# A second weight slot for the merged stage's modulation chunks, bias rows asked for first, gate rows finished on VectorE

## The chip, the cores and the metric

The kernel runs on one core of one Trainium2 chip. The metric is the device time of one execution in microseconds (us). TensorE multiplies, VectorE and ScalarE do elementwise work, GpSimd does some of it and the indirect transfers, and SyncE issues nearly all other transfers. In the profile these are PE (PEld for its weight loads), DVE, ACT, POOL and SP; "SPq" stands for an instruction of SyncE's queue that issues a transfer.

## The reference

The reference is a diffusion backbone of two layers over 256 context tokens and 512 latent tokens, width 1024. Cut to what matters here:

```python
s_l, s_c = silu(c), silu(c_ctx)
for i in range(2):
    m_l = split((s_l @ w_mod[i] + b_mod[i]), 6)      # and m_c from s_c
    h = modulate(rms_norm(x, g_pre_mix[i]), m[0], m[1])
    proj = h @ w_in[i]
    y = concat(attention(proj), rwkv7(proj), neighbourhood(proj)) @ w_out[i]
    x = x + m[2] * rms_norm(y, g_post_mix[i])
    h = modulate(rms_norm(x, g_pre_ffn[i]), m[3], m[4])
    x = x + m[5] * rms_norm(ec_moe(h), g_post_ffn[i])  # 16 experts, top-k tokens per expert
```

The change concerns the first line of the loop: six sections of 1024 columns, for two conditions (latent and context), as two rows of 6144 numbers. The kernel computes them in twelve chunks of 512 columns, `(silu @ w_mod[:, chunk] + b_mod[chunk])`, and multiplies some sections by a norm's gain row on the way, so that the other stages load finished rows.

## The kernel before

One loop runs over the two layers. In a layer the stages follow one another, each a block in which every engine has its own list of instructions; a block ends when all five engines have come to its end. The stages are: `projection`, attention, `rwkv_gates`, the chunked RWKV scan, `mix_route` (output projection, two norms, the router and the top-k choice), `experts`, and `ffn_out` (the last norm and residual).

The class `Modulation` computes a chunk in steps, each on one engine, tied by semaphores. `load` (L156) fetches the chunk's weights, 2 MB, into one of `slots` slots. `load_rows` (L163, L166) fetches its bias and gain rows. `multiply` (L180) makes 8 products on TensorE, each of two passes, into four quarters of PSUM. `keep` (L199) copies them to SBUF on ScalarE. `join` (L190) adds the quarters by a product with a constant, and then adds the bias by a second product (L192), for which it first waits for the rows. A chunk without gain is then copied out on ScalarE (`evict`, L206). One with gain is multiplied on VectorE (`scale`, L214), or copied out and multiplied on GpSimd (`fold`, L221). `store` (L172) writes the row to DRAM. All engines work their lists in order, so a waiting `join` holds whatever stands behind it on TensorE.

The chunks are spread over four places. The first four of layer 0 run ahead of the loop. Chunks 4 to 9 run in `rwkv_gates`, with three weight slots; there TensorE's list alternates `multiply` and `join` for chunks 2 to 5 of the stage, and ends with the bonus products (L1086). Chunks 10 and 11 run in `mix_route` behind the router, with one weight slot: SyncE loads chunk 11 when chunk 10's product is done (`m.load(sync, 1, layer)` behind the two layer branches). TensorE multiplies and joins both chunks before it transposes the lists of chosen tokens (L1901) that VectorE's top-k made. VectorE copies them to `tokens` and `weight`, and the stage ends. In `mix_route` the bodies for the two layers are written out one behind the other, each under a branch: in the first layer each engine runs the long first body and skips the second. Chunks 0 to 3 of the next layer run in `ffn_out` of the first layer. There SyncE asks for the six tiles of the summed expert output, then two gate rows, then the eight bias and gain rows; ScalarE squares the six tiles (L2452) with the `keep` and `evict` of the chunks between them, and the root behind the sixth square releases VectorE's main loop (L2497, L2491).

In `projection` each of the six token tiles is scaled (L301) and shifted (L304) on VectorE, then turned on TensorE (L619) and multiplied.

Of the kernel before, what the change touches and what calls it, by code (L numbers as in the profile page):

```python
# [23 lines left out]
ALU = mybir.AluOpType  # L24
# [3 lines left out]
P = 128  # L28
# [84 lines left out]
class Modulation:  # L113
# [5 lines left out]
    def __init__(self, g, name, chunks, slots, rows=2, pooled=False):  # L119
        self.g, self.name, self.chunks, self.slots, self.rows, self.pooled = g, name, chunks, slots, rows, pooled  # L120
        self.w_loaded = [g.sem(f"{name}_w_loaded{s}") for s in range(slots)]
        self.b_loaded = [g.sem(f"{name}_b_loaded{s}") for s in range(rows)]
        self.product, self.kept, self.joined, self.evicted, self.gained = (
            g.sem(f"{name}_{n}") for n in ("product", "kept", "joined", "evicted", "gained"))
        self.stored = [g.sem(f"{name}_stored{s}") for s in range(rows)]

    def buffers(self, a, w, part, ps, sps):
        self.w, self.part, self.ps, self.sps, self.banks = w, part, ps, sps, len(ps)
        self.bias = a.sb(f"{self.name}_bias", [1, self.rows, MOD_W])
# [10 lines left out]
    def wait_read(self, eng, k):  # L140

        if self.pooled:
            eng.wait_ge(self.evicted, k + 1)
        else:
            self.wait_row(eng, k)

    def wait_row(self, eng, k):

        n = sum(self.has_gain(i) == self.has_gain(k) for i in range(k + 1))
        eng.wait_ge(self.gained if self.has_gain(k) else self.evicted, n)  # L150
# [8 lines left out]
    def load_rows(self, sync, k, layer):  # L159
# [3 lines left out]
        sync.dma_start(self.bias[:, b, :], at(g.b_mod, layer)[c * MOD_W:(c + 1) * MOD_W].unsqueeze(0)  # L163
# [20 lines left out]
    def join(self, pe, k):  # L184
        b = k % self.rows
        pe.wait_ge(self.kept, k + 1)
        pe.wait_ge(self.b_loaded[b], 32 * (k // self.rows + 1))
        if k >= self.banks:
            self.wait_read(pe, k - self.banks)
        pe.matmul(self.sps[k % self.banks], self.g.cst[:, O_SEL:O_SEL + 2], self.part[:, k % 2, :],  # L190
                  start=True, stop=False)
        pe.matmul(self.sps[k % self.banks], self.g.cst[0:1, O_HB:O_HB + 2], self.bias[:, b, :],  # L192
                  start=False, stop=True).then_inc(self.joined, 1)
# [22 lines left out]

    def fold(self, pool, k):
        b = k % self.rows
        pool.wait_ge(self.evicted, k + 1)
        pool.wait_ge(self.b_loaded[b], 32 * (k // self.rows + 1))  # L220
        pool.tensor_tensor(self.row[:, b, :], self.row[:, b, :], self.gain[:, b, :], ALU.mult).then_inc(self.gained, 1)  # L221
# [55 lines left out]
class PreNorm:  # L277
# [179 lines left out]
def projection(nc, g, j, layer):  # L457
# [11 lines left out]
    with ExitStack() as stack:  # L469
# [37 lines left out]
        with nc.Block(no_gpsimd_drain=True) as block:  # L507
# [99 lines left out]
            def _(pool):  # L607
# [2114 lines left out]
```

## Time and profile before

| | us |
|---|---|
| median of 3 runs (lowest, highest) | 2941.09 (2934.48, 2947.53) |
| the profiled execution | 2941.01 |
| its span from the first to the last instruction | 2939.3 |
| PE busy | 2483.4 (84%) |
| DVE busy | 1887.6 (64%) |
| ACT busy | 1348.1 (46%) |
| POOL busy | 378.6 (13%) |

The profiler records each instruction's engine, start and duration. The timeline lists them in order of time; in brackets stands how long the engine had been idle before, and what released it ("issue" where the profile shows no releaser). Starts are in us from the start of the span. The mean granted TensorE clock of the execution is 0.916 of full speed.

### The profile page before, as it was taken

How to read it: one execution, taken by the hardware profiler on the slowest of the kernel's cores; microseconds unless marked ns; L12 is line 12 of the kernel's file. 1: busy time of each engine (PE TensorE's matmuls, PEld its weight loads, DVE VectorE, ACT ScalarE, POOL GpSimd, SP SyncE). 2: the span in 40 equal slices, each digit the busy share in tenths (PEclk: the TensorE clock that was granted, in tenths of full speed). 3: DMA queues.
4: the chain of work that ended last, by engine and by line, in shares of the span. 5: the costliest groups of instructions: out<-in, count | busy, mean ns of one | idle time of the engine just before them, and what ended most of it. 6: DMA issues, size and time to landing. Idle time of an engine off the chain costs nothing. (4 is left out here: it accounts for less than half of the span.)

```text
span 2939.3 us, 55579 instructions
## 1 busy us (share of the span) xinstructions
PE 2483.4 (84%) x23222; PEld 1897.5 (65%) x23222; DVE 1887.6 (64%) x2298; ACT 1348.1 (46%) x1549; POOL 378.6 (13%) x348
## 2 busy tenths in 40 slices
PE   3998878787677999999947997888867599999994
PEld 1998654586544777777617995637755377777772
DVE  2343664554655999999824336645655599989995
ACT  2212544232325777777622115533313367777773
POOL 0011000343001111111000010004420011111100
PEclk8999997899787999999978999988978699999997
DMA  8110004001356999999943100050014699999993
GB/s 288 59 51 26 1 1 148 32 4 66 144 197 217 377 384 383 384 379 381 349 171 119 58 14 20 1 177 4 4 65 184 249 371 378 379 379 384 383 372 135
DMA packets 129916, 567.37 MB, mean 193 GB/s; under 512 B 12152, under 2 KB 35448, under 8 KB 80240
## 3 DMA queue, kind: packets, MB, share of 16 engines
q1 hardware_dynamic: 122528, 539.02, 48.0%
q0 software_dynamic: 7168, 25.17, 3.7%
q8 instruction: 168, 2.75, 0.4%
q14 instruction: 52, 0.43, 0.0%
HBM read 534.69 MB, written 32.60 MB: 193 GB/s over the span
## 5 line engine op out<-in xcount | busy, mean ns | idle before, releaser
L2239 ACT ACTIVATE ff_w_hi<-ff_w_raw 128x2048 fp32r<-128x2048 f32 x376 | 720.3, 1917 | 314.6 <-PE ex_gp L2163 128.5
L2286 DVE TENSOR_TENSOR ff_w_lo<-ff_w_raw,ff_w_hi 128x2048 fp32r<-128x2048 f32 x376 | 835.5, 2284 | 16.5 <-ACT ff_w_hi L2239 16.5
L2157 PE MATMUL ex_up<-ff_w_hi,ex_xe_hi 128*96 128x512 f32 x512 | 205.4, 401 | 5.9 <-ACT ff_w_hi L2239 5.9
L2157 PE MATMUL ex_gp<-ff_w_hi,ex_xe_hi 128*96 128x512 f32 x512 | 205.7, 402 | 3.3 <-DVE ex_xe_lo L2341 3.3
L2308 POOL DMA_INDIRECT summed<-xs,ex_sent x32 | 88.1, 2752 | 919.3 <-ACT xs L2253 460.5
L2157 PE MATMUL ex_yp<-ff_w_hi,ex_hidT_hi 128*96 128x512 f32 x512 | 202.7, 396 | 3.7 <-DVE ex_hidT_lo L2341 3.7
L2158 PE MATMUL ex_up<-ff_w_hi,ex_xe_lo 128*96 128x512 f32 x512 | 203.9, 398 | 0.0
L2158 PE MATMUL ex_gp<-ff_w_hi,ex_xe_lo 128*96 128x512 f32 x512 | 203.7, 398 | 0.0
L2158 PE MATMUL ex_yp<-ff_w_hi,ex_hidT_lo 128*96 128x512 f32 x512 | 203.3, 397 | 0.0
L635 PE MATMUL pj_ps<-pj_w_hi,pj_hT_hi 128*128 128x256 f32 (+1 forms) x576 | 163.5, 284 | 3.4 <-DVE pj_w_lo L561 3.4
L635 PE MATMUL pj_ps<-pj_w_lo,pj_hT_hi 128*128 128x256 f32 (+1 forms) x576 | 162.4, 282 | 0.0
L635 PE MATMUL pj_ps<-pj_w_hi,pj_hT_lo 128*128 128x256 f32 (+1 forms) x576 | 162.4, 282 | 0.0
L2163 PE MATMUL ex_up<-ff_w_lo,ex_xe_hi 128*96 128x512 f32 x512 | 141.5, 398 | 0.0
L2163 PE MATMUL ex_gp<-ff_w_lo,ex_xe_hi 128*96 128x512 f32 x512 | 140.8, 397 | 0.0
L748 PE MATMUL at_pt_ps<-cst,at_e 128*128 128x128 f32 x624 | 108.0, 294 | 38.6 <-ACT at_pT L806 19.8
L2163 PE MATMUL ex_yp<-ff_w_lo,ex_hidT_hi 128*96 128x512 f32 x512 | 140.5, 396 | 0.0
L1327 DVE TENSOR_TENSOR fm<-fm,rc_ps 128x512 f32<-128x512 f32 (+1 forms) x120 | 74.4, 633 | 102.7 <-PE rc_ps L1453 102.1
L635 PE MATMUL pj_ps<-pj_hT_hi,pj_w_hi 128*128 128x384 f32 x352 | 117.6, 334 | 0.0
L635 PE MATMUL pj_ps<-pj_hT_lo,pj_w_hi 128*128 128x384 f32 x352 | 117.6, 334 | 0.0
L635 PE MATMUL pj_ps<-pj_hT_hi,pj_w_lo 128*128 128x384 f32 x352 | 117.6, 334 | 0.0
L838 DVE TENSOR_REDUCE at_mx<-at_sc_ps 128x1 f32<-128x768 f32 (+1 forms) x88 | 71.0, 807 | 72.3 <-PE at_sc_ps L735 72.3
L748 PEld LDWEIGHTS at_pt_ps<-cst,at_e 128*128 128x128 f32 x624 | 68.2, 144 | 72.9 <-issue 34.3
(358 smaller groups left out, 5288.5 us busy)
## 6 DMA issues: line engine op xcount, KB each, us to landing
ff_w_raw<-w_e_gate SPq DMA_DIRECT2D x128, 1024.0 KB, 6.7
ff_w_raw<-w_e_up SPq DMA_DIRECT2D x128, 1024.0 KB, 10.2
ff_w_raw<-w_e_down SPq DMA_DIRECT2D x128, 1024.0 KB, 8.2
pj_w<-w_in SPq DMA_DIRECT2D x20, 1024.0 KB, 5.5
rk_pmh<-w_mod SPq DMA_DIRECT2D x8, 2048.0 KB
mod_w<-w_mod SPq DMA_DIRECT2D x4, 2048.0 KB, 14.9
rg_mod_w<-w_mod SPq DMA_DIRECT2D x4, 2048.0 KB
mo_w<-w_out SPq DMA_DIRECT2D x2, 4096.0 KB, 14.3
```

The costliest lines, as they stand in the source:

```text
L635: mm = pe.matmul(out, stationary, moving, start=(wk is whk and hk is hhk and k == 0), stop=(last and k == KD - 1))
L748: mm = pe.transpose(b.pt_ps[:, half, j, :], b.e[:, m % 4, kt * P:(kt + 1) * P], g.ident)
L838: link(dve.tensor_reduce(b.mx[:, m:m + 1], b.sc_ps[:, m % 2, 0:keys], AX_X, ALU.max))
L1327: dve.tensor_tensor(dst, dst, src, ALU.add).then_inc(s.inverse, 1)
L2157: pe.matmul(out[:, half, :], hi(2 * q + i), w_hi[:, i, cols], start=(q == 0 and i == 0), stop=False)
L2158: pe.matmul(out[:, half, :], lo(2 * q + i), w_hi[:, i, cols], start=False, stop=False)
L2163: mm = pe.matmul(out[:, half, :], hi(2 * q + i), w_lo[:, i, cols], start=False, stop=(q == 3 and i == 1))
L2239: act.activation(f.w_hi[:, n % HI_SLOTS, :, :], f.w_raw[:, n % RAW_SLOTS, :, :], ACT.Copy).then_inc(s.hi, 1)
L2286: eng.tensor_tensor(f.w_lo[:, n % HI_SLOTS, :, :], f.w_raw[:, n % RAW_SLOTS, :, :], f.w_hi[:, n % HI_SLOTS, :, :].bitcast(F32), ALU.subtra ...
L2308: pool.indirect_dma_start(g.summed[:, :], bass.IndirectOffsetOnAxis(sent[:, u:u + 1], 0), ye[:, u, :], None, compute_op=ALU.add).then_inc( ...
```

## The change

- `Modulation` gets `bias_by`. With `"pe"` it is as before. With `"pool"` or `"dve"` the bias row is loaded to two partitions, and `join` leaves out the bias product and no longer waits for the rows.
- `rwkv_gates` uses `bias_by="dve"`: the new `finish` adds the bias on VectorE and, where there is a gain, multiplies by it in a second instruction. `evict` of its chunks without gain is gone from ScalarE. TensorE's order becomes multiply 2, multiply 3, join 2, multiply 4, join 3, multiply 5, join 4, join 5. `finish(2)` stands ahead of the two `r.b` instructions (L1138), `finish(3)` to `finish(5)` behind them.
- `mix_route` uses `bias_by="pool"` (`fold` now adds, then multiplies, two GpSimd instructions) and two weight slots. The second slot is the memory of `hn` and `hT`, so SyncE waits for the last router product and for the last two stores of `hn`, then loads chunk 11, and only then the four expert parts that it asked for right behind the last store before.
- `ffn_out`: SyncE asks for the bias and gain rows first, then for the tiles and the gate rows. ScalarE's order of squares, keeps and evicts is changed. VectorE's `scale(2)` moves from the front of its list into the main loop.
- `projection`: the shift of the four latent tiles moves from VectorE to GpSimd.

```diff
     def join(self, pe, k):
-        b = k % self.rows
+        b, own = k % self.rows, self.bias_by == "pe"
         pe.wait_ge(self.kept, k + 1)
-        pe.wait_ge(self.b_loaded[b], 32 * (k // self.rows + 1))
+        if own:
+            pe.wait_ge(self.b_loaded[b], 32 * (k // self.rows + 1))
...
+    def finish(self, dve, k):
+        b = k % self.rows
+        row = self.row[:, b, :]
+        dve.wait_ge(self.joined, k + 1)
+        dve.wait_ge(self.b_loaded[b], 32 * (k // self.rows + 1))
+        if k >= self.rows:
+            dve.wait_ge(self.stored[b], 16 * (k // self.rows))
+        last = dve.tensor_tensor(row, self.sps[k % self.banks], self.bias[:, b, :], ALU.add)
+        last.then_inc(self.biased, 1)
+        dve.wait_ge(self.biased, k + 1)
+        if self.has_gain(k):
+            dve.scalar_tensor_tensor(row, row, float(self.chunks[k] // 2 in (1, 4)), self.gain[:, b, :],
+                                     ALU.add, ALU.mult).then_inc(self.gained, 1)
+        else:
+            dve.sem_inc(self.gained, 1)
...
     def fold(self, pool, k):
-        pool.tensor_tensor(self.row[:, b, :], self.row[:, b, :], self.gain[:, b, :], ALU.mult).then_inc(self.gained, 1)
+        pool.tensor_tensor(row, row, self.bias[:, b, :], ALU.add).then_inc(self.biased, 1)
+        pool.wait_ge(self.biased, k + 1)
+        pool.tensor_tensor(row, row, self.gain[:, b, :], ALU.mult).then_inc(self.gained, 1)
...
@@ projection
-            dve.wait_ge(self.scaled, t + 1)
-            dve.tensor_tensor(self.h[:, t, :], self.h[:, t, :], self.shift[:, int(t >= NTC), :],
-                              ALU.add).then_inc(self.shifted, 1)
+            if t < NTC:
+                dve.wait_ge(self.scaled, t + 1)
+                self.shift_by(dve, t)
+    def gpsimd(self, pool):
+        for t in range(NTC, NT):
+            pool.wait_ge(self.scaled, t + 1)
+            self.shift_by(pool, t)
...
@@ rwkv_gates, TensorE
-                for k in range(2, MOD_N):
-                    m.multiply(pe, k)
-                    m.join(pe, k)
+                m.multiply(pe, 2)
+                m.multiply(pe, 3)
+                m.join(pe, 2)
+                m.multiply(pe, 4)
+                m.join(pe, 3)
+                m.multiply(pe, 5)
+                m.join(pe, 4)
+                m.join(pe, 5)
...
@@ mix_route, SyncE
                     store(N - 1)
+                    sync.wait_ge(s.routed4, N)
+                    for i in range(2):
+                        sync.wait_ge(hn_stored[i], 16 * (N // 2))
+                    m.load(sync, 1, layer)
                     for n in range(LEAD, RAW_SLOTS):
                         sync.dma_start(f.w_raw[:, n, :, :], expert_part(g, layer, 0, n - LEAD)).then_inc(f.w_loaded[n], 16)
-                    for i in range(2):
-                        sync.wait_ge(hn_stored[i], 16 * (N // 2))
                 by_layer(sync, body)
-                m.load(sync, 1, layer)
...
@@ ffn_out, SyncE
+                with sync.If(layer < DEPTH - 1):
+                    for k in range(MOD_AHEAD):
+                        m.load_rows(sync, k, following)
                 for t in order:
                     sync.dma_start(y[:, t, :], g.summed[t * P:(t + 1) * P, :]).then_inc(y_loaded[t], 16)
...
@@ ffn_out, ScalarE
-                    for n in range(NT):
-                        if n in (1, 3, 5):
-                            m.keep(act, n // 2)
-                            if not m.has_gain(n // 2):
-                                m.evict(act, n // 2)
-                        square(n)
+                    square(0)
+                    m.keep(act, 0)
+                    square(1)
+                    square(2)
+                    m.evict(act, 0)
+                    square(3)
+                    m.keep(act, 1)
+                    square(4)
+                    square(5)
                     root()
+                    m.evict(act, 1)
+                    m.keep(act, 2)
                     m.keep(act, 3)
```

## Rows read from the trace of the kernel before

**Rows 1.** The page, 40 slices of the span: bytes moved per time.

```profile
GB/s 288 59 51 26 1 1 148 32 4 66 144 197 217 377 384 383 384 379 381 349 171 119 58 14 20 1 177 4 4 65 184 249 371 378 379 379 384 383 372 135
```

**Rows 2.** Timeline of the first layer's merged stage: start, us, instruction [idle before <-releaser].

```profile
851.42 0.36 SPq L1801 DMA_DIRECT2D normed<-rt_hn  x1
...
865.93 1.91 PE L180 MATMUL mo_ps<-xs,silu 128*32 128x512 f32 x2 [4.51 <-issue]
871.58 3.64 PE L180 MATMUL mo_ps<-xs,silu 128*32 128x512 f32 x14 [3.74 <-issue]
...
875.42 0.38 SPq L156 DMA_DIRECT2D xs<-w_mod  x1
...
881.43 0.18 DVE L2046 COPY rt_gates<-rt_best 16x64 f32<-16x64 f32 x1
...
884.59 3.64 PE L180 MATMUL mo_ps<-xs,silu 128*32 128x512 f32 x16 [6.38 <-DMA xs<-w_mod]
...
888.94 1.86 PE L190 MATMUL mo_ps<-mo_junk,cst 128*2 128x512 f32 x2 [0.72 <-ACT mo_junk L199]
...
892.53 0.26 PE L1901 MATMUL rt_lps<-cst,rt_chosen 16*96 16x16 f32 x1
...
893.30 1.25 POOL L221 TENSOR_TENSOR mo_z<-mo_z 2x512 f32<-2x512 f32 x1 [13.14 <-ACT mo_z L206]
...
896.32 7.31 ACT L2258 ACTIVATE ff_w_hi<-ff_w_raw 128x2048 fp32r<-128x2048 f32 x4 [3.10 <-PEq L1776]
```

**Rows 3.** Transfers issued in that stage (last store, chunk 10): KB, us to landing.

```profile
normed<-rt_hn SPq DMA_DIRECT2D x1, 512.0 KB, 11.0
...
xs<-w_mod SPq DMA_DIRECT2D x1, 2048.0 KB, 7.9
```

**Rows 4.** Timeline of the second layer's merged stage.

```profile
2278.82 0.36 SPq L1801 DMA_DIRECT2D normed<-rt_hn  x1
...
2306.21 3.64 PE L180 MATMUL mo_ps<-xs,silu 128*32 128x512 f32 x16 [11.22 <-DMA xs<-w_mod]
...
2307.97 0.15 DVE L2046 COPY rt_gates<-rt_best 16x64 f32<-16x64 f32 x1
...
2316.26 7.31 ACT L2258 ACTIVATE ff_w_hi<-ff_w_raw 128x2048 fp32r<-128x2048 f32 x4 [3.11 <-PEq L1776]
```

**Rows 5.** Timeline of the first layer's last stage, `ffn_out`.

```profile
1491.29 1.06 ACT L2452 ACTIVATE fo_junk<-xs 128x1024 f32<-128x1024 f32 x1 [10.81 <-DMA xs<-summed]
...
1492.25 0.25 SPq L163 DMA_DIRECT2D nx_bias<-b_mod  x1
...
1500.55 1.87 PE L190 MATMUL fo_mod_sps<-fo_mod_part,cst 128*2 128x512 f32 x2 [9.29 <-DMA nx_gain<-gains]
...
1507.85 0.60 ACT L199 ACTIVATE fo_mod_part<-fo_mod_ps 128x512 f32<-128x512 f32 x1 [0.73 <-PE fo_mod_ps L180]
...
1513.74 1.04 ACT L2452 ACTIVATE fo_junk<-xs 128x1024 f32<-128x1024 f32 x1
...
1517.16 2.48 DVE L2497 SCALAR_TENSOR_TENSOR xs<-xs,fo_st,fo_gate 128x1024 f32<-128x1024 f32 x2
```

**Rows 6.** Timeline of the first layer's gates stage.

```profile
511.45 3.55 PE L180 MATMUL rg_ns<-rg_mod_w,silu 128*32 128x512 f32 x16
...
515.22 0.40 SPq L156 DMA_DIRECT2D rg_mod_w<-w_mod  x1
...
520.01 3.55 DVE L1138 SCALAR_TENSOR_TENSOR rk_b<-rk_b,rk_nkk 128x1536 f32<-128x1536 f32 x2
...
531.24 4.75 PE L1086 MATMUL rg_z<-cst,rg_tmp 128*128 128x2 f32 x24
```

**Rows 7.** First layer's projection (timeline), and GpSimd's groups (line, shape, count, busy, mean ns).

```profile
69.88 1.28 DVE L301 SCALAR_TENSOR_TENSOR xs<-xs,stats,pj_gain 128x1024 f32<-128x1024 f32 x1
...
95.57 1.03 PE L619 MATMUL pj_tp<-cst,xs 128*128 128x128 f32 x8
...
L1617 POOL TENSOR_TENSOR vb<-vb,ro_ln 128x1536 f32<-128x1536 f32 x2 | 6.8, 3424 | 4.4 <-DMA ro_ln<-rows 4.4
```

More of the change, by code:

```diff
@@ L113, with __init__ @@
 class Modulation:
-    def __init__(self, g, name, chunks, slots, rows=2, pooled=False):
-        self.g, self.name, self.chunks, self.slots, self.rows, self.pooled = g, name, chunks, slots, rows, pooled
+    def __init__(self, g, name, chunks, slots, rows=2, bias_by="pe"):
+        self.g, self.name, self.chunks, self.slots, self.rows, self.bias_by = g, name, chunks, slots, rows, bias_by
         self.w_loaded = [g.sem(f"{name}_w_loaded{s}") for s in range(slots)]
         self.b_loaded = [g.sem(f"{name}_b_loaded{s}") for s in range(rows)]
-        self.product, self.kept, self.joined, self.evicted, self.gained = (
-            g.sem(f"{name}_{n}") for n in ("product", "kept", "joined", "evicted", "gained"))
+        self.product, self.kept, self.joined, self.evicted, self.biased, self.gained = (
+            g.sem(f"{name}_{n}") for n in ("product", "kept", "joined", "evicted", "biased", "gained"))
         self.stored = [g.sem(f"{name}_stored{s}") for s in range(rows)]
@@ L147, in wait_row @@
     def wait_row(self, eng, k):
-        n = sum(self.has_gain(i) == self.has_gain(k) for i in range(k + 1))
-        eng.wait_ge(self.gained if self.has_gain(k) else self.evicted, n)
+        if self.bias_by == "pe":
+            n = sum(self.has_gain(i) == self.has_gain(k) for i in range(k + 1))
+            eng.wait_ge(self.gained if self.has_gain(k) else self.evicted, n)
+        else:
+            eng.wait_ge(self.gained, k + 1)
     def load(self, sync, k, layer):
@@ L162, in load_rows @@
             self.wait_row(sync, k - self.rows)
-        sync.dma_start(self.bias[:, b, :], at(g.b_mod, layer)[c * MOD_W:(c + 1) * MOD_W].unsqueeze(0)
+        parts = 1 if self.bias_by == "pe" else 2
+        sync.dma_start(self.bias[:, b, :], at(g.b_mod, layer)[c * MOD_W:(c + 1) * MOD_W].partition_broadcast(parts)
                        ).then_inc(self.b_loaded[b], 16)
@@ L184, in join @@
     def join(self, pe, k):
-        b = k % self.rows
+        b, own = k % self.rows, self.bias_by == "pe"
         pe.wait_ge(self.kept, k + 1)
-        pe.wait_ge(self.b_loaded[b], 32 * (k // self.rows + 1))
+        if own:
+            pe.wait_ge(self.b_loaded[b], 32 * (k // self.rows + 1))
         if k >= self.banks:
             self.wait_read(pe, k - self.banks)
[L190 to L193, printed above, removed]
+        mm = pe.matmul(self.sps[k % self.banks], self.g.cst[:, O_SEL:O_SEL + 2], self.part[:, k % 2, :],
+                       start=True, stop=not own)
+        if own:
+            mm = pe.matmul(self.sps[k % self.banks], self.g.cst[0:1, O_HB:O_HB + 2], self.bias[:, b, :],
+                           start=False, stop=True)
+        mm.then_inc(self.joined, 1)
     def keep(self, act, k):
@@ L1033, in _ @@
                     m.keep(act, k)
-                    if not m.has_gain(k):
-                        m.evict(act, k)
             @block.tensor
@@ L1118, in _ @@
                 scan(3)
-                m.scale(dve, 0)
+                m.finish(dve, 0)
                 for d in range(2):
@@ L1128, in _ @@
                     if d == 0:
-                        m.scale(dve, 1)
+                        m.finish(dve, 1)
                 link(dve.tensor_tensor(tmp[:, :, :], r.kd[:, 0:2, :], r.kd[:, 2:4, :], ALU.add))
@@ L1136, in _ @@
                 dve.wait_ge(normed, 1)
+                m.finish(dve, 2)
                 for d in range(2):
@@ L1139, in _ @@
                                                   ALU.mult, ALU.mult))
-                m.scale(dve, 4)
-                m.scale(dve, 5)
+                m.finish(dve, 3)
+                m.finish(dve, 4)
+                m.finish(dve, 5)
                 dve.wait_ge(bonus_out, 1)
@@ L2479, in _ @@
             def _(dve):
-                with dve.If(layer < DEPTH - 1):
-                    m.scale(dve, 2)
                 dve.wait_ge(s.squared, NT)
```

30 lines of the change are left out of this document (18 added, 12 removed).

## The prediction

> **What bounds the kernel now.** I read the page's slices first. Bytes move at 371 to 384 GB/s through two long stretches, slices 14 to 19 and 33 to 39 [rows 1]; these are the experts of the two layers, and nothing in the change adds or removes a byte there. So the gain or loss has to come from the stages between them, where hardly anything moves, and there a microsecond saved at a stage's end is a microsecond of the whole, since each block waits for all engines. I then read the timeline of each touched stage for the wait that ends last. In the merged stage of layer 0 the lists of tokens are ready at 881.6, but TensorE transposes them only at 892.5: it first waits 6.38 us for chunk 11's weights, which were asked for only when chunk 10 had been multiplied [rows 2]. In layer 1 the same wait is 11.22 us, with lists ready at 2308.1 [rows 4]. In `ffn_out` the first join waits 9.29 us for its gain row, asked for behind eight large transfers, and ScalarE's squares stand behind that join's eviction [rows 5]. In the gates stage nothing waits long; TensorE works off joins and products in series until the bonus products at 531.2 [rows 6].
>
> **The merged stage, layer 0.** The new load of chunk 11 waits for the last store of `hn`: issued 851.4, landed 11.0 later, 862.4 [rows 2, 3]. With the 7.9 us of chunk 10's load, which also had four expert parts behind it [rows 3], it lands at 870.3, ahead of need. The price is that the four expert parts start behind it, 11 us later. They cost nothing as long as the experts first use the parts loaded earlier: ScalarE's four first splits take 7.3 us from the stage's end [rows 2], and six megabytes at 384 GB/s from 862.4 are there by about 880. If that cover were gone, the worst is those 11 us.
> What is late next is TensorE itself. It idles 4.51 us ahead of chunk 10's product and 3.74 us within it, with no releaser in the profile [rows 2]; without these it would have begun at 861.4. I read them as instructions that had not arrived: this engine has just skipped the second layer's body, and the queues were full. The Trainium skill ("Runtime: NRT & Kernel Launch", Instruction fetch mechanics) says that a taken branch out of the loaded window costs a fetch by DMA; the rows agree, and its size is theirs.
> If both gaps stay, chunk 10's product is done at 875.4 as now; keep and one join pair bring 877.5. From a product's start to the end of its own join pair are 888.94 + 1.86 - 884.59 = 6.2 us [rows 2], so chunk 11 is joined at 883.7, the bias pair being gone. Then GpSimd's row: it starts 0.8 after the join ended, takes 1.25 now and 2.5 with the added add, and the stage ends 1.8 after it [rows 2]: 883.7 + 0.8 + 2.5 + 1.8 = 888.8, against 896.3: 7.5 us saved. The lists (883.7 plus a microsecond or two) are not last any more; this path is. If the first gap shrinks by 2 us, because the queues stand empty from 862.4 until the new loads move, it is 9.5. With no gap at all chunk 11 starts when its weights land: 870.3 + 6.2 + 5.1 = 881.6, but the lists bound it at about 883: 13 us. If the fetch instead had to wait until the new six megabytes are through (about 880, some 8 us later than 871.6), nothing is saved. I take **8.5**, nearest to the rows as they are, ends 0 and 13.
>
> **The merged stage, layer 1.** The last store is issued at 2278.8; with 11.0 it lands at 2289.8, chunk 11 at 2297.7. Product and join end at 2303.9, GpSimd's path at 2309.0, and the lists (2308.1, some 1.3 us to the end) at 2309.4. Against 2316.3 that is **6.8** us [rows 2 to 4]. Ends: 5, should chunk 11 take 2 us longer, and 7.
>
> **`ffn_out`, layer 0 only.** Eight row transfers of 0.25 us and the gaps between them move ahead of the tiles: 2.4 us later for the first tile, so the first square starts at 1493.7, the keep behind it ends at 1495.4, and the first join starts there instead of at 1500.55 [rows 5]. From this join's start to keep 1 are 1507.85 - 1500.55 = 7.3 us: keep 1 at 1502.7. Two squares follow, the last starting at 1504.6. From the last square to the main loop are 3.4 us now, of which 0.5 is the `scale(2)` that moves away: loop at 1507.5 instead of 1517.2, 9.7 saved. `scale(2)` now stands in the loop, 0.7 us: **9.0**. Ends: 6 (each transfer ahead of the tiles takes 0.5 and the tiles land later) and 10. In layer 1 SyncE skips the rows by a branch at the head of the kernel's last stage, which no row prices; bounded by nothing and by TensorE's 4.5 us gap [rows 2], I take **0.3** lost, since a few instructions are skipped and not a body.
>
> **The gates stage, both layers.** A join pair takes 1.86 us at TensorE's lower level, 1.2 GHz [rows 2], and half of it at the upper, 2.4 GHz. Chunks 0 and 1 lose their bias pairs, so multiply 2 starts at 511.45 - 1.9 = 509.5 and ends between 511.4 and 513.1, by the level it runs at (here it ran at 3.55 us, the lower one [rows 6]). That releases chunk 5's load, now 515.2; 7.9 us later it is 519.3 to 521.0. TensorE has by then worked off multiplies 3 and 4 and joins 2 and 3, and waits for it: this load takes the place of the joins as what is late. Multiply 5 and joins 4 and 5 take 1.9 + 0.95 + 0.95 at the upper level. But join 5 also waits until VectorE has read chunk 3's bank, and `finish(3)` stands behind the two `r.b` instructions, which ended at 523.6 [rows 6]; bonus then at 524.6, 6.6 saved. At the lower level it is 521.0 + 3.6 + 1.9 + 1.9 = 528.4, 2.8 saved. I take **4.5** a layer, 9.0 in both. `finish` is two VectorE instructions where `scale` was one, 0.7 us more for chunks 0 and 1, beside waits of that engine; SyncE's stores of chunks 6 and 7 now wait for `finish` instead of ScalarE's evictions; behind them stand only the rows of later chunks, which `finish` needs some microseconds after. ScalarE loses two evictions, on which only these stores and TensorE's banks depended.
>
> **Projection.** The shifts on GpSimd: its rows give 3.42 us for 1536 columns [rows 7], so 2.3 for 1024. TensorE turns the last tile at 95.6 and VectorE scales the first of the four by 71.2 [rows 7]: four shifts in series need 9.2 of 24 us. Nothing is gained, since TensorE is busy there and waits for no tile, and nothing lost: 0. Each VectorE instruction that GpSimd has to wait for would add 1.28.
>
> **Sum.** 8.5 + 6.8 + 9.0 + 9.0 - 0.3 = 33.0 us. The profiled execution took 2941.0, as the median of the runs did, so no correction is needed: **2908 us**.
>
> **The rivals.** (1) Instructions keep TensorE waiting until the new loads have drained in layer 0's merged stage, or VectorE meets such gaps after its own skip, now on the path. The first loses all 8.5; the second puts the lists at 881.6 + 8.2 + 1.3 = 891.1, saving 5. For it speak both gaps in full queues; against it that the first fetch got through while they were full. Time 2910 to 2917. (2) Chunk 5's load, in the gates, lands so late and TensorE's level falls so often that nothing is saved there: 2917. For it speaks 3.55 us where the upper level gives 1.9 [rows 6]; against it that the joins' removal alone is worth 4 us. Both rivals together: 2926. (3) Slower: GpSimd's shifts hold up TensorE in both projections. To cost 33 us they must end 16.5 us late in each layer, 71.2 + 4T = 95.6 + 16.5, T = 10.2 us. They decide from there on; 2.3 by the rows is far below. The Trainium skill ("SBUF — State Buffer", Who interferes with whom) has a rule that speaks for it: a GpSimd instruction and a VectorE instruction with two SBUF inputs exclude each other for their whole length. By the rows, one such VectorE instruction ahead of each shift makes 3.6 us, a third of T. Time then 2941 to 2960. (4) The change does not do what it says: the second slot's load, held by the store's landing, arrives no earlier than now. Only the merged stages return to before: 2924.
>
> **How the numbers follow.** Forecast 0.66, rival 1 0.14, rival 2 0.10, both 0.04, rival 3 0.03, rival 4 0.03. The forecast's own ends (0.5 to 1 of each part's spread, the parts being independent) are 2899 to 2916; rivals 1, 2 and 4 reach 2924. Range 2898 to 2924. 0.5% is 14.7 us, and about what a measurement of this kernel can tell from no change; faster than 2926.3 by that: 0.91, within it 0.06 (both rivals, and part of 3), slower 0.03.
>
> **What would show it.** In the changed profile the lists should be transposed within 3 us of VectorE's last list copy in both layers; chunk 11's load should be issued near 11 us after the last store; the first join of `ffn_out` should follow its keep with no wait for a transfer and the main loop start some 16 us after the first square; the gates' multiply 5 should be released by its load; TensorE should show no wait for shifted tiles. The prediction is wrong if one of these waits has only moved: a longer gap ahead of chunk 10's product, a first expert split that waits for weights, or a bonus product no earlier.

## The result: 0.985 of the time before

| | before | changed |
|---|---|---|
| median of the runs on one chip, us | 2939.36 (2934.48 to 2947.53) | 2899.32 (2884.97 to 2900.12) |
| ratio, with its 95% interval | | 0.985 (0.9811 to 0.9888) |
| the profiled execution, us | 2941.01 | 2898.76 |
| its span, us | 2939.3 | 2897.2 |
| mean granted TensorE clock | 0.916 | 0.921 |

2908 us had been forecast. Applied to the 2941.09 us from which the sum started, the ratio gives 2897 us, a microsecond below the low end of the range (its interval, 2886 to 2908 us, reaches over that end); a second series (`changed_again`, below) gave 0.9861 (0.9839 to 0.9883), 2900 us. The sign and the places were as forecast, the size was not: 33 us had been summed up, and the spans of the two profiled executions differ by 42.1. The table lays that difference out by stages; each span runs from one row of the trace to another, named in the first column.

| stage, and the rows between which it is measured | before | changed | saved | forecast |
|---|---|---|---|---|
| merged stage, layer 0: last store of `hn` to the experts' first split | 44.90 | 31.89 | 13.0 | 8.5 |
| merged stage, layer 1: the same | 37.44 | 30.86 | 6.6 | 6.8 |
| gates, layer 0: first product to the chunk scan's first copy | 42.86 | 33.81 | 9.1 | 4.5 |
| gates, layer 1: the same | 41.58 | 36.21 | 5.4 | 4.5 |
| `ffn_out`, layer 0: first product to the next stage's first row load | 52.24 | 44.60 | 7.6 | 9.0 |
| `ffn_out`, layer 1: first tile load to the end | 32.15 | 32.21 | -0.1 | -0.3 |
| projections, both: first row load to the attention's first load | 440.82 | 443.40 | -2.6 | 0 |
| all that the change doesn't touch | | | 3.1 | 0 |

In the kernel before, the gates stage and layer 0's `ffn_out` are measured from these two products, and `ffn_out` to this load:

```profile
493.72 3.64 PE L180 MATMUL rg_ns<-rk_pmh,silu 128*32 128x512 f32 x16
...
1487.76 3.51 PE L180 MATMUL fo_mod_ps<-ff_w_raw,silu 128*32 128x512 f32 x16 [8.51 <-PEq L2114]
...
1540.00 0.33 SPq L315 DMA_DIRECT2D pj_gain<-mod_rows  x1
```

The last row of the table is no gain of the change. Attention of layer 0, whose code is the same, took 203.25 us before, 205.88 in the changed kernel (granted clock 0.50 and 0.92 in its last two twelfths, 0.58 and 1.00 before), and between 198.9 and 204.7 in the kernels below.

The bytes per slice on the changed kernel's page answer to [rows 1]:

```profile
GB/s 284 68 52 26 1 1 114 68 4 67 147 176 292 383 383 379 380 380 385 338 206 88 66 24 4 1 180 4 4 65 197 280 377 384 384 383 379 382 370 126
```

In the slices that the experts fill, bytes still move at 370 to 385 GB/s (371 to 384 before); the gain lies between them. The timeline of layer 0's merged stage answers to [rows 2] (start, us, instruction, idle before and releaser):

```profile
844.48 0.36 SPq L1845 DMA_DIRECT2D normed<-rt_rows  x1
...
856.93 0.40 SPq L161 DMA_DIRECT2D rt_rows<-w_mod  x1
857.19 4.11 PE L186 MATMUL mo_ps<-xs,silu 128*32 128x512 f32 x16 [2.33 <-issue]
857.42 2.81 SPq L1862 DMA_DIRECT2D ff_w_raw<-w_e_up  x4
...
865.23 3.42 PE L186 MATMUL mo_ps<-rt_rows,silu 128*32 128x512 f32 x16 [2.19 <-DMA rt_rows<-w_mod]
...
872.40 1.25 POOL L250 TENSOR_TENSOR mo_z<-mo_z 2x512 f32<-2x512 f32 x1
...
874.87 0.18 DVE L2091 COPY rt_gates<-rt_best 16x64 f32<-16x64 f32 x1
...
875.17 0.26 PE L1946 MATMUL rt_lps<-cst,rt_chosen 16*96 16x16 f32 x1 [4.80 <-DVEq L2092]
...
876.37 7.31 ACT L2303 ACTIVATE ff_w_hi<-ff_w_raw 128x2048 fp32r<-128x2048 f32 x4 [5.38 <-PEq L1820]
```

Chunk 10's product is one piece now, behind an idle time of 2.33 us instead of 4.51 and 3.74. Chunk 11's load is asked for 12.5 us after the last store and its product starts 8.3 us later. GpSimd is done at 873.7, and then TensorE waits 4.80 us for the lists: VectorE's top-k is what ends last, not GpSimd's row. Layer 1 answers to [rows 4]:

```profile
2244.61 0.36 SPq L1845 DMA_DIRECT2D normed<-rt_rows  x1
...
2256.78 0.40 SPq L161 DMA_DIRECT2D rt_rows<-w_mod  x1
...
2265.13 3.52 PE L186 MATMUL mo_ps<-rt_rows,silu 128*32 128x512 f32 x16 [5.36 <-DMA rt_rows<-w_mod]
...
2273.78 0.14 DVE L2091 COPY rt_gates<-rt_best 16x64 f32<-16x64 f32 x1
...
2275.47 3.71 ACT L2303 ACTIVATE ff_w_hi<-ff_w_raw 128x2048 fp32r<-128x2048 f32 x2 [4.46 <-PEq L1820]
```

The load's product starts 20.5 us after the last store (27.4 before), and the lists end last here too, by 0.2 us: GpSimd is done at 2273.68, VectorE's last copy at 2273.92. The gates stage of layer 0 answers to [rows 6]:

```profile
497.82 3.12 PE L186 MATMUL rg_ns<-rk_pmh,silu 128*32 128x512 f32 x16
...
512.81 1.92 PE L186 MATMUL rg_ns<-rg_mod_w,silu 128*32 128x512 f32 x16
...
514.93 0.40 SPq L161 DMA_DIRECT2D rg_mod_w<-w_mod  x1
...
522.53 3.55 DVE L1180 SCALAR_TENSOR_TENSOR rk_b<-rk_b,rk_nkk 128x1536 f32<-128x1536 f32 x2 [0.15 <-DVE rm_row L234]
...
522.84 2.37 PE L186 MATMUL rg_ns<-rg_mod_w,silu 128*32 128x512 f32 x16 [2.81 <-DMA rg_mod_w<-w_mod]
...
528.20 2.84 PE L1127 MATMUL rg_z<-cst,rg_tmp 128*128 128x2 f32 x24
```

Chunk 5's load takes 7.9 us and ends the wait ahead of product 5. The bonus products begin 30.4 us after the stage's first product, instead of 37.5, and take 2.84 us instead of 4.75: TensorE's granted clock was 0.98 there, its upper level (2.4 GHz), and 0.57 before. Product 2 ran at the upper level too (granted 1.00, 0.53 before), 1.92 us instead of 3.55. The last stage of layer 0 answers to [rows 5]:

```profile
1465.61 3.64 PE L186 MATMUL fo_mod_ps<-ff_w_raw,silu 128*32 128x512 f32 x16 [8.16 <-PEq L2159]
...
1467.82 3.81 SPq L2472 DMA_DIRECT2D xs<-summed  x6
...
1473.15 1.86 PE L197 MATMUL fo_mod_sps<-fo_mod_part,cst 128*2 128x512 f32 x2 [3.90 <-ACT fo_mod_part L208]
...
1484.94 2.48 DVE L2546 SCALAR_TENSOR_TENSOR xs<-xs,fo_st,fo_gate 128x1024 f32<-128x1024 f32 x2
...
1497.04 5.36 SPq L2466 DMA_DIRECT2D stream<-xs  x6
...
1501.30 0.19 ACT L2522 ACTIVATION_READ_ACCUMULATOR fo_junk<-xs 128x1 f32 x1
...
1510.21 0.33 SPq L352 DMA_DIRECT2D pj_gain<-mod_rows  x1
```

The first join follows its keep, and the loop begins 19.3 us after the first product instead of 29.4. But the six stores of the stream leave together at 1497.04, 12.1 us into the loop (6.8 before), because chunk 3's row stands ahead of them in SyncE's list and is now finished two tiles later. The next stage begins 8.7 us after ScalarE's last square; before it was 6.9.

In the projection (an answer to [rows 7]) each shift takes 2.4 us on GpSimd:

```profile
72.03 2.39 POOL L337 TENSOR_TENSOR xs<-xs,pj_shift 128x1024 f32<-128x1024 f32 x1 [71.58 <-DVE xs L330]
73.06 2.44 DVE L330 SCALAR_TENSOR_TENSOR xs<-xs,stats,pj_gain 128x1024 f32<-128x1024 f32 x1
```

### The profile page after: what moved, and what is told of

The parts are those of the page before. It is cut to its first block and busy times, and to the rows that moved or that the text cites. A ratio compares the mean times of both kernels' runs of the same rounds, so it can differ in the third digit from the quotient of the medians.

```text
span 2897.2 us, 55527 instructions
## 1 busy us (share of the span) xinstructions
PE 2464.5 (85%) x23190; PEld 1894.8 (65%) x23190; DVE 1888.6 (65%) x2302; ACT 1345.3 (46%) x1545; POOL 403.9 (14%) x360
```

## The experiments

Most kernels are the changed kernel with one thing put back or moved; stages are measured between the rows of the table above. `gates_alternating`, `gates_bias_pairs`, `rows_behind` and `shift_back` have one execution each (2893.77, 2908.32, 2903.31 and 2902.69 us), so that of these the stages are compared and not the times.

**The expert parts ahead of chunk 11's load (`parts_first`).** This tells the queue's share in TensorE's gaps from the second slot's.

```diff
+                    for n in range(LEAD, RAW_SLOTS):
+                        sync.dma_start(f.w_raw[:, n, :, :], expert_part(g, layer, 0, n - LEAD)).then_inc(f.w_loaded[n], 16)
                     sync.wait_ge(s.routed4, N)
                     for i in range(2):
                         sync.wait_ge(hn_stored[i], 16 * (N // 2))
                     m.load(sync, 1, layer)
-                    for n in range(LEAD, RAW_SLOTS):
-                        sync.dma_start(f.w_raw[:, n, :, :], expert_part(g, layer, 0, n - LEAD)).then_inc(f.w_loaded[n], 16)
```

> The changed kernel, with SyncE asking for the four expert parts right behind the last store again, ahead of chunk 11's load (the second slot stays). Theory: TensorE's gaps around chunk 10's product in layer 0's merged stage are instruction packets that wait behind bulk transfers; with the queues full again the gaps come back (4 us or more ahead of the product and within it together, 2.3 in the changed kernel, 8.3 in the kernel before), and chunk 10's product is done 22 to 24 us after the last store instead of 16.8. Chunk 11's load lands some 25.5 us after that store (the parts drained 19.6 us after it in the kernel before, 2 MB at 384 GB/s behind them), and its product is 10.3 to 11 us from the experts' first split: stage end 36 us after the last store in both layers, against 31.9 and 30.9: 9 us slower, 2908 us. Rival 1: the gaps come from the skipped body alone and depend on no transfer: gap of 2.3 us or none, product done at 17 us, the same stage end. Rival 2: the second slot alone carries the gain wherever its load stands: stage ends unchanged, 2899 us.

Measured: 2910.91 us (2905.93 to 2915.64), ratio to the kernel before 0.9892 (0.9872 to 0.9912). The gaps are back, on a TensorE whose own list is unchanged (timeline of layer 0's merged stage):

```profile
860.07 0.38 SPq L161 DMA_DIRECT2D rt_rows<-w_mod  x1
...
861.41 3.63 PE L186 MATMUL mo_ps<-xs,silu 128*32 128x512 f32 x15 [4.65 <-issue]
...
867.18 0.59 PE L186 MATMUL mo_ps<-xs,silu 128*32 128x512 f32 x1 [2.14 <-issue]
...
875.12 3.64 PE L186 MATMUL mo_ps<-rt_rows,silu 128*32 128x512 f32 x16 [4.98 <-DMA rt_rows<-w_mod]
```

4.65 and 2.14 us, with the product done 21 us after the last store (16.8 in the changed kernel; 22 to 24 had been expected): rival 1 falls. Rival 2 falls as well: the stages end 38.7 and 37.6 us after that store instead of 31.9 and 30.9, in layer 1 as late as with one slot. The load took 15.0 us behind the four parts (15.5 in layer 1), where it takes 8.3 ahead of them; that is 6.7 us more in layer 0, and the stages are 6.8 and 6.7 longer. Expected were 4 to 5: the sum had let the product start as the bytes ended, but these end near 873, and the product starts 2 us behind.

**One slot, the parts behind the load (`parts_last_one_slot`).** The kernel before, with the order alone changed.

```diff
-                    for n in range(LEAD, RAW_SLOTS):
-                        sync.dma_start(f.w_raw[:, n, :, :], expert_part(g, layer, 0, n - LEAD)).then_inc(f.w_loaded[n], 16)
...
                 m.load(sync, 1, layer)
+                for n in range(LEAD, RAW_SLOTS):
+                    sync.dma_start(f.w_raw[:, n, :, :], expert_part(g, layer, 0, n - LEAD)).then_inc(f.w_loaded[n], 16)
```

> The kernel before, with one thing changed: in the merged stage SyncE asks for the four expert parts behind chunk 11's load instead of ahead of it. One slot, bias on TensorE. Theory (instruction packets wait behind bulk transfers): in layer 0 the gaps of 4.51 and 3.74 us shrink to 2.3 or less, chunk 10's product is done 17 us after the last store instead of 23.9, the load asked for then takes 7.9 us or less, and the product of chunk 11 is 11.7 us from the stage's end: 36.7 us against 44.9, 8 us saved. In layer 1 there is no gap: product done at 13.5, load 7.9, 10.05 to the end: 31.5 against 37.4, 6 us saved. Together 14 us, 2926 us, so that the second slot itself would be worth only some 5 us. Rival: the gaps do not depend on the transfers: layer 0's stage end at 24 + 8 + 11.7 = 43.7 us, 1 us saved, with layer 1 some 7 us, 2933 us.

Measured: 2932.04 us (2926.84 to 2933.11), ratio 0.9966 (0.9953 to 0.9979). Merged stages 40.9 and 33.7 us: 4.0 and 3.7 saved. In layer 0 that lies between theory (8) and rival (1). In layer 1 it is less than both (6 and 7): TensorE made chunk 11's join and bias pairs there at a granted clock of 0.50, in 3.6 us against 1.9 in the kernel before (0.94).

```profile
865.82 1.92 PE L180 MATMUL mo_ps<-xs,silu 128*32 128x512 f32 x2 [2.64 <-issue]
869.15 3.64 PE L180 MATMUL mo_ps<-xs,silu 128*32 128x512 f32 x14 [1.42 <-issue]
```

The gaps are half of [rows 2], 4.06 us instead of 8.25, but not gone: part of each is the skipped body, part is the queue. Order alone is worth 4 us a layer, the slot without it (`parts_first` against before, with the bias on GpSimd) 6.2 in layer 0 and nothing in layer 1, both together 13.0 and 6.6.

What stood in the queues can be seen. In the view of the DMA queues, cut to single microseconds, one packet of the instruction queue q8 comes in 1.6 to 3.8 us ahead of each piece of the product. That it is TensorE's is read from this sequence: 863 and 869 in the kernel before, 858 and 864 in `parts_first`, 862 and 866 in `parts_last_one_slot`. First the kernel before, 863 to 864, then the changed one, 854 to 855 (queue, kind: packets, MB, share of 16 engines):

```profile
## 3 DMA queue, kind: packets, MB, share of 16 engines
q1 hardware_dynamic: 62, 0.41, 98.0%
q8 instruction: 1, 0.02, 6.4%
```

```profile
## 3 DMA queue, kind: packets, MB, share of 16 engines
q1 hardware_dynamic: 47, 0.15, 36.4%
q8 instruction: 1, 0.02, 8.4%
```

The same 0.02 MB passes once among engines that are 98% busy with bulk, and once while SyncE is waiting for the store to land and they are not. The Trainium skill ("Runtime: NRT & Kernel Launch", Instruction fetch mechanics) says that a taken branch out of the loaded window waits for a fetch by DMA; the trace agrees. In the profiles of these kernels the idle time ahead of the product is 2.1 to 2.6 us in nearly idle queues and 4.5 to 4.7 in full ones.

In the eight kernels that have the slot and the changed order, only the first gap is short in each. The second one is back in two of them: 4.20 us in `gates_bias_pairs`, 1.77 in `shift_back`. In these two the load of chunk 11 was asked for 1.0 and 0.8 us before TensorE began chunk 10's product, in the six others at most 0.3 us before. In `gates_bias_pairs` the q8 packet ahead of the second piece comes in at 865 to 866, among engines that are 101% busy, now with the new load:

```profile
861.91 1.91 PE L186 MATMUL mo_ps<-xs,silu 128*32 128x512 f32 x2 [2.39 <-issue]
868.03 3.37 PE L186 MATMUL mo_ps<-xs,silu 128*32 128x512 f32 x14 [4.20 <-issue]
```

Still the stages end 32.4 and 31.9 us after the last store, against 31.9 in the changed kernel, with the lists last. So in `gates_bias_pairs` the second gap was there in full, and the stage was only half a microsecond longer. Behind the gap TensorE ran at its upper level (granted 1.00): from the start of chunk 11's product to the end of its join it took 4.4 us, where the changed kernel took 5.1.

**Gates, products and joins in turn again (`gates_alternating`), and bias pairs back on TensorE (`gates_bias_pairs`).**

```diff
-                m.multiply(pe, 2)
-                m.multiply(pe, 3)
-                m.join(pe, 2)
...
+                for k in range(2, MOD_N):
+                    m.multiply(pe, k)
+                    m.join(pe, k)
```

> The changed kernel, with TensorE's order in the gates stage back to product and join in turn for chunks 2 to 5; the bias stays on VectorE. Measure: from the start of the stage's first product to the start of the bonus products, 30.4 us in layer 0 and 31.1 in layer 1 of the changed kernel, 37.5 and 37.0 in the kernel before. Theory: the removed bias pairs carry the gain, since after product 2 the joins and products need 3 x (0.72 + 0.95) + 2 x 1.9 = 8.8 us and chunk 5's load needs 8 anyway: 0.5 to 1.5 us later than in the changed kernel, 31 to 32.5. Rival: the order carries it: 34 or more.

```diff
-        m = Modulation(g, "rm", list(range(4, 4 + MOD_N)), 3, 3, bias_by="dve").buffers(
+        m = Modulation(g, "rm", list(range(4, 4 + MOD_N)), 3, 3).buffers(
...
                     m.keep(act, k)
+                    if not m.has_gain(k):
+                        m.evict(act, k)
...
-                m.finish(dve, 4)
-                m.finish(dve, 5)
+                m.scale(dve, 4)
+                m.scale(dve, 5)
```

> The changed kernel, with the gates stage's bias back on TensorE (second pair of passes in each join, evictions on ScalarE, one VectorE instruction for chunks with gain); the products stay ahead of the joins. Same measure: 30.4 and 31.1 us in the changed kernel, 37.5 and 37.0 in the kernel before. Theory: the pairs of chunks 0 and 1 hold up product 2 and with it chunk 5's load by 2 x 0.95, those of chunks 4 and 5 stand behind product 5: 3.8 us later, 34 to 35. Rival: the order carries the gain: 31 to 32. In both stages the time depends on TensorE's granted clock, which the rows show.

Measured, to the bonus products: 29.9 and 31.0 us in turn, so that with the pairs gone the products' place is worth nothing that these profiles show (the five kernels with the changed gates have 30.3 to 30.9 and 30.8 to 31.4); 33.4 and 32.3 with the pairs, 3.0 and 1.2 longer than the changed kernel and less than expected. The pairs of chunks 0 and 1 did hold up chunk 5's load (asked for 20.0 and 19.0 us after the stage's first product instead of 17.1 and 18.1), but from product 5 to the bonus products it is 5.5 us with the pairs and 5.4 and 4.9 without, since there the last join waits for VectorE instead. Either part alone takes more than half of the gain (the pairs' removal 7.6 and 6.1 us, the order 4.1 and 4.7, both together 7.1 and 5.9): they replace one another and don't add up. What ends last is seen in the alternating kernel:

```profile
519.30 1.02 PE L197 MATMUL rg_ns<-rk_pmh,cst 128*2 128x512 f32 x2 [0.82 <-ACT rk_pmh L208]
...
520.25 2.84 PE L1122 MATMUL rg_z<-cst,rg_tmp 128*128 128x2 f32 x24
```

Its product 5 waits for no load, which had time to land behind the joins. The last join begins when ScalarE's copy of chunk 5 and VectorE's addition for chunk 3, which ends at 519.15, are both done; that is as late as in the changed kernel.

**The rows behind the tiles in `ffn_out` (`rows_behind`).**

```diff
-                with sync.If(layer < DEPTH - 1):
-                    for k in range(MOD_AHEAD):
-                        m.load_rows(sync, k, following)
                 for t in order:
...
                 with sync.If(layer < DEPTH - 1):
+                    for k in range(MOD_AHEAD):
+                        m.load_rows(sync, k, following)
                     for k in range(MOD_AHEAD):
                         m.store(sync, k)
```

> The changed kernel, with the bias and gain rows of the next layer's chunks asked for behind the tiles and gate rows again in the last stage of layer 0; ScalarE's new order and the place of VectorE's rows stay. Measure: from the start of that stage's first product to VectorE's main loop, 19.3 us in the changed kernel and 29.4 in the kernel before. Theory: the first join waits for its gain row and starts 12.8 us after the product's start, as in the kernel before; from there to the loop the new order of ScalarE needs 11.8 us as in the changed kernel, against 16.6 before: loop at 24.6, so that the rows' place is worth 5.3 us of the 10 and ScalarE's order the rest. Rival: the rows' place carries all: loop at 29.

```profile
1479.20 1.86 PE L197 MATMUL fo_mod_sps<-fo_mod_part,cst 128*2 128x512 f32 x2 [8.87 <-DMA nx_gain<-gains]
...
1491.15 2.48 DVE L2545 SCALAR_TENSOR_TENSOR xs<-xs,fo_st,fo_gate 128x1024 f32<-128x1024 f32 x2
```

Loop 24.5 us after the first product at 1466.69, where 24.6 was expected: the rows' place is worth 5.1 us, and ScalarE's new order with `scale(2)` moved into the loop the other 4.9.

**The shift back on VectorE (`shift_back`).**

```diff
-            if t < NTC:
-                dve.wait_ge(self.scaled, t + 1)
-                self.shift_by(dve, t)
+            dve.wait_ge(self.scaled, t + 1)
+            self.shift_by(dve, t)
...
-                norm.gpsimd(pool)
```

> The changed kernel, with the shift of the four latent tiles in the projection back on VectorE. Theory: the move to GpSimd gained and cost nothing: the projections last the same within 1 us (220.8 and 222.7 us from the first row's load to the attention's first load; 220.0 and 220.9 in the kernel before), and what differs follows the granted clock. Rival: GpSimd's shifts hold TensorE up: 1 to 2 us less in each layer with the shift on VectorE, at the same clock.

Measured: projections 219.6 and 220.1 us, 1.1 and 2.5 less than the changed kernel's, which speaks for the rival. Over all eleven profiles it is less: 220.4 and 221.3 us on average in the seven kernels that shift on GpSimd, 219.8 and 220.5 in the four on VectorE, with overlapping values. So the move costs half a microsecond a layer, if anything. What it did to VectorE is plain. All its scalings of one kernel, first the changed one, then `shift_back` (count: shortest, median, longest, ns):

```profile
L330 DVE SCALAR_TENSOR_TENSOR xs<-xs,stats,pj_gain x12: 1277/1280/2464, 56.4 to 1548.0; 128x1024 f32<-128x1024 f32 x12
```

```profile
L330 DVE SCALAR_TENSOR_TENSOR xs<-xs,stats,pj_gain x12: 1275/1277/1284, 59.9 to 1552.8; 128x1024 f32<-128x1024 f32 x12
```

**Three edits that follow from the rows (`three_edits`).** ScalarE's copy of chunk 1 behind the root, the stream's stores between the rows, chunk 3 finished ahead of the `r.b` instructions.

```diff
-                    m.keep(act, 1)
                     square(4)
                     square(5)
                     root()
+                    m.keep(act, 1)
...
-                    for k in range(MOD_AHEAD):
-                        m.store(sync, k)
-                    store(lambda t: g.stream[t * P:(t + 1) * P, :], order, g.stream_stored)
+                    m.store(sync, 0)
+                    m.store(sync, 1)
+                    for n, t in enumerate(order):
+                        sync.wait_ge(s.added, n + 1)
+                        sync.dma_start(g.stream[t * P:(t + 1) * P, :], y[:, t, :]).then_inc(g.stream_stored, 16)
+                        if n in (1, 3):
+                            m.store(sync, 2 + n // 2)
...
                 m.finish(dve, 2)
+                m.finish(dve, 3)
                 for d in range(2):
...
-                m.finish(dve, 3)
```

> The changed kernel with three edits, each in a stage of its own. (1) Last stage of layer 0: ScalarE copies out chunk 1's quarters behind the root instead of ahead of the last two squares; VectorE's main loop then starts 17 us after the stage's first product instead of 19.3. (2) There SyncE stores the first tiles of the stream as they are done and puts the rows of chunks 2 and 3 between them; now all six tiles wait behind chunk 3's row and leave in one burst of 8.7 us, and the next layer's instructions come in only when it is through: the next stage starts 1.8 us nearer to the end of the loop. (3) Gates: VectorE finishes chunk 3 ahead of its two long products, so that the last join does not wait for it: bonus products 1.2 us earlier in both layers. Sum 2.2 + 1.8 + 2.4 = 6.4 us, 2893 us. Rival: each of the three has something else right behind it (the gate row for the loop, the barrier for the stage's end, the product of chunk 5 for the bonus): 0 to 2 us, 2898 us.

Measured: 2897.85 us (2897.07 to 2901.12), ratio 0.986 (0.984 to 0.988): no gain. The loop starts 17.3 us after the first product, and the next stage 7.2 us after the last square, both near what was expected. But the stage as a whole is 0.6 us longer:

```profile
1488.73 0.60 ACT L208 ACTIVATE fo_mod_part<-fo_mod_ps 128x512 f32<-128x512 f32 x1 [3.02 <-PE fo_mod_ps L186]
...
1491.38 0.68 DVE L223 SCALAR_TENSOR_TENSOR nx_row<-fo_mod_sps,nx_gain 2x512 f32<-2x512 f32 x1 [4.07 <-PE fo_mod_sps L200]
```

VectorE met chunk 2's row 4.07 us too early in its loop. The later copy of chunk 1 held up TensorE, which waited 2.83 us for it (0.73 in the changed kernel): a wait moved, as the rival said. The granted clock added to it: it was 0.59 in this stretch and 1.00 in the changed kernel, and chunk 1's join and chunk 2's product took 3.2 us longer. The 0.6 us themselves are less than the spread of this stage, which took 44.2 to 47.9 us in the six kernels that have it as changed (47.9 in `shift_back`, where TensorE stayed at 0.50). In the gates the bonus products begin after 29.9 and 29.6 us, 0.5 and 1.5 earlier.

**The changed kernel again, and four small edits on it (`changed_again`, `four_small_edits`).** The edits of the gates and of the stores as above, ScalarE's copy of chunk 1 between the last two squares, and the shifts on VectorE as in `shift_back`.

```diff
-                    m.keep(act, 1)
                     square(4)
+                    m.keep(act, 1)
                     square(5)
```

> The changed kernel once more, on the same chip and in the same rounds as four_small_edits, for the comparison of the two and for the spread of the stages that differ by nothing but TensorE's granted clock. Expected 2899 us; layer 0's merged stage 31.9 us from the last store to the experts' first split, layer 1's 30.9, as in all kernels that keep that part. If the gates' 30.4 and 31.1 us were luck of the clock, they come out 1 us or more longer here.

> The changed kernel with four small edits. (1) Last stage of layer 0: ScalarE copies out chunk 1's quarters between the last two squares, since it stood idle 1.8 us for them ahead of both: main loop 1.2 us earlier (18.1 us after the stage's first product instead of 19.3), and TensorE is not held up, as it was when this copy stood behind the root. (2) The stream's tiles are stored as they are done, the rows of chunks 2 and 3 between them: from the last square to the next stage 7.2 us instead of 8.9. (3) Gates: chunk 3 finished ahead of VectorE's two long products: bonus products 0.5 and 1.5 us earlier. (4) The projection's shifts back on VectorE: 0.4 us in layer 0 and 0.9 in layer 1. Sum 1.2 + 1.7 + 2.0 + 1.3 = 6.2 us less than the changed kernel in the same rounds, 2893 us. Rival: the edits hit waits that something else ends, as one of the three edits did: within 1 us of the changed kernel.

Measured: 2892.02 us (2887.62 to 2901.82) and 2890.37 us (2883.9 to 2894.51), ratios 0.9861 (0.9839 to 0.9883) and 0.9852 (0.9831 to 0.9873). By the times alone the two can't be told apart. By stages the edits do what they say: `ffn_out` 41.9 us against 45.4, the gates' bonus products after 29.0 and 30.0 us against 30.9 and 31.3. That is 6.9 us; the profiled spans differ by 5.6 (2889.6 and 2895.2). A part of it is the clock: against the first changed profile, 44.6 us, `ffn_out` gains 2.7 and not 3.6. It is the fastest kernel measured here, by less than the spread of the runs. In `changed_again` the merged stages are 31.9 and 30.4 us and the bonus products begin after 30.9 and 31.3, so that neither gain is a matter of one execution; but the time from the bonus products to the scan, in layer 0, 5.34 us before and 3.43 in the first changed profile, is 5.26 in the second.

## Why the prediction was right and wrong

**Merged stage, layer 0: the mis-sized term, 8.5 forecast, 13.0 measured.** The load came as described, 12.5 us after the store (11.0 forecast) with 8.3 us to its product (7.9). The step that failed is "If both gaps stay" and the path added up behind it, 7.5 us saved, next to which 8.5 was taken. Two sizes in it were wrong. The gaps shrank from 8.25 us to 2.33, and 0.47 by which the product, 4.11 us instead of 3.64, was stretched; the cause had been named ("the queues stand empty from 862.4 until the new loads move") and was given only 2 us, where `parts_last_one_slot` and the changed kernel show 4.2 and 5.5 of the 8.25. And what follows the gaps was priced at TensorE's lower level: 6.2 us from the start of chunk 11's product to the end of its join, 5.1 measured. Either alone comes near to what was measured. Without gaps the prediction's own other end is 13 us. With gaps of 6.59 us, in `gates_bias_pairs`, the prediction's path gives an end 35.7 us after the store (an estimate: 888.8 - 851.4, less the 1.7 us by which these gaps are shorter); it came after 32.4. How the 4.5 us divide between the two stays open. That other end, 13 us with the lists last, came true. The price named for the expert parts was nothing, and the first split waits for no weights.

**Merged stage, layer 1: 6.8 forecast, 6.6 measured.** Load, product and lists followed each other as written. What the prediction didn't see is that the slot would have been worth nothing here had the parts stayed ahead of the load: with that order `parts_first` took 37.6 us, the kernel before 37.4.

**Gates: 4.5 a layer forecast, 9.1 and 5.4 measured, mis-sized too.** Up to the bonus products 7.1 and 5.9 us were saved, around the 6.6 that the prediction had for the upper level; it took 4.5 as a middle towards 2.8 for the lower level, at which product 5 didn't run (2.37 and 1.92 us). That lower end was itself the step that failed: in layer 1 of `changed_again` product 5 did run mostly there (3.32 us, granted 0.57), and 5.8 us were still saved. The waits named were the right ones: 2.81 us for chunk 5's load in layer 0, and 1.20 us in layer 1 for VectorE's reading of chunk 3's bank. A further 1.9 us of layer 0 is the bonus products themselves at the upper level, a term that the sum had not; in layer 1 of this profile and in layer 0 of `changed_again` that part didn't come, so it can't be put down to the change, and 9.1 is luck to that extent.

**`ffn_out`: 9.0 forecast, 7.6 measured.** The loop was forecast 9.7 us earlier and came 10.1 earlier; the row in the loop cost 0.6 where 0.7 was forecast. The step that failed lies behind both: `scale(3)` moves two tiles back as well, which was not costed, and SyncE's queue behind it, the row's store and the six stores of the stream, was not followed. Those now leave in one burst, and the next stage starts 8.7 us after the last square instead of 6.9: 1.8 us given back. In `three_edits` and `four_small_edits`, with the stores spread again, it is 7.2 and 7.1. In layer 1 the stage is 0.06 us longer, less than its spread (31.9 to 33.1 us over all profiles), so that no cost of the skipped rows is seen. One sign doesn't fit the prediction's own sum: "some 16 us after the first square" would be 13.8 by its 1493.7 and 1507.5; measured are 13.5.

**Projection: nothing gained, nothing forecast.** 2.4 us a shift (2.3 forecast), and rival 3 is far from its 10.2. The half microsecond a layer is less than the spread among kernels with the same code there (219.9 to 220.8 and 220.2 to 222.6 us).

**The rivals.** Rival 1 had its cause right and its sign wrong for the first fetch: the new order emptied the queues at that moment. For the second it did occur in part, in `gates_bias_pairs`: 4.20 us behind the new load, at a cost of half a microsecond. Rivals 2, 3 and 4 didn't occur. From the 33 us forecast to the 42.1 measured, three terms were too small by 10.0 (merged stage and gates of layer 0, gates of layer 1), two too large by 1.6 (merged stage of layer 1, `ffn_out` of layer 0), the branch by 0.2; the projections took 2.6, and 3.1 was found where nothing was changed.

## What to carry to other kernels

When a stage begins behind a long skipped body, ask what the queues hold at the moment when its first instructions come in: delaying a bulk transfer that nobody needs yet can be worth as much as an added buffer, and the buffer may give nothing while that transfer stands ahead of its load. When a step is moved later on its engine, follow the store behind it and the whole of that queue to the end of the stage. Where a forecast has two ends with a named cause between them, price the cause from rows at both ends rather than take the rows as they stand; and price TensorE's part of a path at both of its levels, since here stages with the same code differed by 2 to 4 us with the granted clock (gates of layer 0: 33.8 to 36.2 us, `ffn_out`: 44.2 to 47.9).

## What the runs showed of the hardware

- A packet of instructions waits in the same DMA engines as the data: TensorE's idle time ahead of the same product was 2.33 us (2.11 in `changed_again`) with the queues nearly empty and 4.51 to 4.65 with 4 MB queued. Within the product it was 4.20 us once a new load was moving (`gates_bias_pairs`).
- The same load of 2 MB took 8.3 us ahead of 4 MB of expert parts, and 15.0 and 15.5 us behind them (from its issue to the product that waits for it).
- One of VectorE's scalings in each projection, with both inputs in SBUF, took 2.44 us (2.46 in layer 1) instead of 1.28, in all seven kernels that shift on GpSimd (longest 2.46 to 2.47) and in none that shifts on VectorE (at most 1.29): it began at 73.06 while GpSimd's shift ran until 74.42, and ended 1.1 us after that. The Trainium skill ("SBUF — State Buffer", Who interferes with whom) says that two such instructions exclude each other for their whole length; the trace agrees. VectorE's two subtractions at 71.86 in the same shift, with one input in PSUM, took 1.28 us for both as in the kernel before.
